# Softmax normalisation folded into the transposes of the second block's attention

### Which function is being tuned?

```python
def _window_attn(q, k, v, sink):
    ...
    scores = jnp.einsum('bnqhgd,bnjhd->bnhgqj', qb, kb).astype(jnp.float32) * (HEAD_DIM ** -0.5)
    ...
    scores = jnp.where(valid[None, :, None, None], scores, NEG_INF)
    ...
    probs = jax.nn.softmax(jnp.concatenate([scores, sink_b], axis=-1), axis=-1)[..., :-1]
    out = jnp.einsum('bnhgqj,bnjhd->bnqhgd', probs.astype(v.dtype), vb)

def _memory_attn(q, km, vm):
    scores = jnp.einsum('bshd,bmhd->bhsm', q, km).astype(jnp.float32) * (HEAD_DIM ** -0.5)
    probs = jax.nn.softmax(scores, axis=-1)
    out = jnp.einsum('bhsm,bmhd->bshd', probs.astype(vm.dtype), vm)
```

### What was edited?

VectorE no longer multiplies the probabilities by the inverse sums; it stops at the reciprocal. ScalarE writes, for each head, two copies of the identity, each row of a copy scaled by the inverse sum of the query on that row. TensorE's `turn` then is an ordinary float32 product of the probabilities with such a scaled identity, and no longer a transpose with the constant identity, so the turned probabilities come out scaled. ScalarE's new step `scaled(u + 1)` stands ahead of `copy(u)` and `exps(u + 2)`. The two sets of scaled identities, used in turn, lie in a tile of `PT` that is free during the mixers.

```diff
-        self.squared = sem("squared")
+        self.squared, self.inverse_ready = sem("squared"), sem("inverse_ready")
+        self.shares = net.PT[:, 23, :].rearrange("p (b t m) -> p b t m", b=2, t=2)
...
         def turn(u):
-            pe.wait_ge(self.prob_ready, u + 1)
+            pe.wait_ge(self.exp_ready, self.exps_before[u + 1])
             if u >= 3:
                 pe.wait_ge(self.turned_copied, u - 2)
+            pe.wait_ge(self.prob_ready, u + 1)
             for kt in range(2):
                 for t in range(2):
-                    last = nc.tensor.transpose(self.turned_bank(u)[:, LAT * kt + P * t:LAT * kt + P * t + P],
-                                               mem.prob[:, u % 4, t, P * kt:P * kt + P], net.const(C_IDENT))
+                    last = nc.tensor.matmul(self.turned_bank(u)[:, LAT * kt + P * t:LAT * kt + P * t + P],
+                                            mem.prob[:, u % 4, t, P * kt:P * kt + P], self.shares[:, u % 2, t, :],
+                                            start=True, stop=True)
             last.then_inc(self.turned, 1)
...
+        def scaled(u):
+
+            act.wait_ge(self.inverse_ready, u + 1)
+            if u >= 2:
+                act.wait_ge(self.turned, u - 1)
+            for t in range(2):
+                last = act.activation(self.shares[:, u % 2, t, :], net.const(C_IDENT), ACT.Copy,
+                                      scale=mem.stat[:, u, 2 + t:3 + t])
+            last.then_inc(self.prob_ready, 1)
+
...
         exps(0)
+        scaled(0)
         exps(1)
         for t in range(2):
             act.wait_ge(self.transformed, t + 3)
             act.activation(mem.spectrum[:, t, :], net.ps[4 + t][:, 0:LAT], ACT.Copy).then_inc(self.transform_taken, 1)
+        scaled(1)
         copy(0)
         exps(2)
...
         for u in range(1, self.N):
+            if u + 1 < self.N:
+                scaled(u + 1)
             copy(u)
             if u + 2 < self.N:
                 exps(u + 2)
...
-            link(nc.vector.reciprocal(total, total))
-            for t in range(2):
-                last = nc.vector.tensor_scalar(mem.prob[:, u % 4, t, :], mem.prob[:, u % 4, t, :],
-                                               mem.stat[:, u, 2 + t:3 + t], None, ALU.mult)
-            last.then_inc(self.prob_ready, 1)
+            nc.vector.reciprocal(total, total).then_inc(self.inverse_ready, 1)
```

### What did one profiled run look like?

The page is one execution under the profiler, slowest core; times in us unless marked ns, Lnnn a source line. Parts: engine busy times, 40 slices in busy tenths (PEclk is TensorE's granted clock), DMA queues, the critical chain, the costliest instruction groups (busy, mean ns, idle before and its releaser), DMA issues. The chain is left out here.

```text
span 2166.0 us, 41984 instructions
## 1 busy us (share of the span) xinstructions
PE 1941.1 (90%) x18072; PEld 1680.1 (78%) x18072; DVE 1215.8 (56%) x2093; ACT 828.2 (38%) x1460; POOL 294.6 (14%) x350
## 2 busy tenths in 40 slices
PE   5998787778789999999999559999898999898997
PEld 4886445767757888888978449999868999768997
DVE  3323757345445743353565657864577765577753
ACT  3321464224223421222334134543365444365432
POOL 2001204401404000002200202101112001111001
PEclk9999896997998999999999759999999999999998
DMA  9232762011042322222332005555414546314543
GB/s 320 80 97 78 236 213 78 4 55 48 4 131 85 98 97 92 86 95 97 110 105 98 0 27 170 176 195 176 136 43 153 194 152 200 115 59 157 181 156 112
DMA packets 249002, 255.03 MB, mean 118 GB/s; under 512 B 6914, under 2 KB 247186, under 8 KB 248690
## 3 DMA queue, kind: packets, MB, share of 16 engines
q1 hardware_dynamic: 247344, 251.19, 36.0%
q0 software_dynamic: 864, 0.98, 0.2%
q10 hardware_dynamic: 610, 0.18, 0.0%
HBM read 251.28 MB, written 1.05 MB: 116 GB/s over the span
## 5 line engine op out<-in xcount | busy, mean ns | idle before, releaser
L529 DVE TENSOR_TENSOR RING_rounded<-RING,SC_rounded 128x1024 fp32r<-128x1024 f32 (+2 forms) x390 | 459.3, 1220 | 278.0 <-ACT SC_rounded L522 277.7
L549 PE MATMUL bank<-OT_rounded,SC_rounded 128*128 128x256 f32 (+1 forms) x1808 | 574.9, 318 | 27.2 <-DVE PT L1268 11.4
L550 PE MATMUL bank<-HT_rounded,SC_rounded 128*128 128x256 f32 (+1 forms) x1808 | 570.9, 316 | 0.0
L551 PE MATMUL bank<-OT_rounded,RING_rounded 128*128 128x256 f32 (+1 forms) x1808 | 569.0, 315 | 0.0
L522 ACT ACTIVATE SC_rounded<-RING 128x1024 fp32r<-128x1024 f32 (+2 forms) x390 | 372.4, 1006 | 322.5 <-DMA RING<-in_l_mlp_w 186.0
L549 PEld LDWEIGHTS bank<-OT_rounded,SC_rounded 128*128 128x128 f32 x1808 | 343.6, 190 | 56.2 <-issue 14.5
L551 PEld LDWEIGHTS bank<-OT_rounded,RING_rounded 128*128 128x128 f32 x1808 | 342.8, 190 | 25.5
L550 PEld LDWEIGHTS bank<-HT_rounded,SC_rounded 128*128 128x128 f32 x1808 | 343.4, 190 | 22.5
L549 PE MATMUL bank<-PT_rounded,SC_rounded 128*128 128x256 f32 (+1 forms) x896 | 277.5, 310 | 5.0 <-DVE RING_rounded L529 5.0
L550 PE MATMUL bank<-PT_rounded,SC_rounded 128*128 128x256 f32 (+1 forms) x896 | 276.5, 309 | 0.0
L551 PE MATMUL bank<-PT_rounded,RING_rounded 128*128 128x256 f32 (+1 forms) x896 | 275.9, 308 | 0.0
(11 more groups left out here) (520 smaller groups left out, 2819.2 us busy)
## 6 DMA issues: line engine op xcount, KB each, us to landing
RING<-in_l_mlp_w SPq DMA_DIRECT2D x64, 1024.0 KB, 5.2
RING<-in_l_mod_w SPq DMA_DIRECT2D x48, 1024.0 KB, 6.7
RING<-in_w_ffn_in SPq DMA_DIRECT2D x44, 1024.0 KB, 5.1
RING<-in_l_w_in SPq DMA_DIRECT2D x25, 1024.0 KB, 5.3
RING<-in_w_ffn_out SPq DMA_DIRECT2D x16, 768.0 KB, 4.3
RING<-in_w_in SPq DMA_DIRECT2D x10, 1024.0 KB, 5.2
RING<-in_w_ffn_out SPq DMA_DIRECT2D x16, 640.0 KB, 4.0
RING<-in_l_w_out SPq DMA_DIRECT2D x8, 1024.0 KB, 5.0
```

Source lines behind the costliest of these rows:

```text
L529: net.nc.vector.tensor_tensor(low, whole, net.high4(s, m)[:, 0:self.w.kts[s], :].bitcast(F32), ALU.subtract).then_inc(self.split_ready, 1)
L549: net.nc.tensor.matmul(bank[:, tokens], high, x_high, start=start, stop=False)
L550: net.nc.tensor.matmul(bank[:, tokens], high, x_low, start=False, stop=False)
L551: return net.nc.tensor.matmul(bank[:, tokens], low, x_high, start=False, stop=stop)
```

### How fast was the old version?

| what | before |
|---|---|
| time, median of 3 runs | 2170.89 us (2169.09 to 2175.52) |
| time of the profiled execution | 2167.82 us |
| its span in the trace | 2166.0 us |
| TensorE matmul busy, whole span | 1941.1 us (90%) |
| VectorE busy | 1215.8 us (56%) |
| ScalarE busy | 828.2 us (38%) |
| transposes of the 12 heads, first layer | from 1567 us on |
| mixers of the second layer | 1879 to 1922 us |

### Faster or slower?

Change in run time: +0.65%.

The changed kernel takes 2184.34 us (median of 5 runs, 2180.91 to 2190.61) against 2170.89 before (5 runs): 13.45 us more. The ratio of the times is 1.0065 with a 95% interval of 1.0045 to 1.0086; it is not the quotient of the two medians, and by it the difference is 14.1 us (9.8 to 18.7). The profiled execution took 2181.16 us, its span 2179.3.

A forecast was written before the change was run, and what follows sets the result against it. The prediction took TensorE's round, almost level with VectorE's chain, to bound the mixers' period: 7.2 us lost in windowed heads plus 0.5 us per layer in memory heads, together plus 8 us, giving 2179 us, between 2170 and 2189.

The forecast's parts named there:

- a longer round of TensorE: Mixers of the two second-block layers: the turn becomes eight passes over 128 columns, the round about 3.1 us instead of 2.65.
- the four added passes: TensorE's turn in each head: four more passes add an estimated 0.45 us.
- price of 0.135 us for a pass: TensorE's turn: a 128-column pass taken as half of a 256-column pass of the weighing, 1.08 us for four.
- sum for a layer: Mixers: eight windowed heads lose 0.45 us each, memory heads plus 0.5 us per layer; together plus 8 us over both layers.
- the memory heads: Heads where VectorE also has rotations: win little, ScalarE's step holds up exponentials and Fourier copies; plus 0.5 us per layer.
- VectorE's gain: Mixers: two scalings of 350 ns leave VectorE's chain, 0.70 us per head, 16.8 over 24 heads; little can shorten the period.
- way to a faster kernel: Score and weighing times mostly stalls that shrink, passes only 0.05 us: period about 2.3 us, time 2164 us; chance of faster 0.09.
- ScalarE's loop: Mixers: exponentials, VectorE's reciprocal, scaled identity, copy, next exponentials become serial, coming near 3 us.
- the price of ScalarE's new activations: ScalarE in each head: two 128x128 activations take 0.56 us by the nearest row.

### Why was the prediction right, and what it missed?

The forecast was 2179 us (2170 to 2189, slower by over 0.3% with a chance of 0.63); measured were 2184.34 us, 13.45 us more than before (14.1 by the ratio of 1.0065, whose interval is 9.8 to 18.7 us). The mechanism that it named for the loss, a longer round of TensorE, was there and made some 8 of the 14.3 us by which the mixers grew. Another 5 us came from a place for which its sum had no term, and the measured time lies inside the range because the range was wide enough for that.

**Main cause.** The change lengthens TensorE's round, and that round sets the period of a head. A turn became eight passes of an ordinary float32 product instead of four transposes, 1.09 us instead of 0.58, and the period went from 2.65 to 3.15 us. With that one part of the change alone, the kernel before took 9.8 us more (ratio 1.0045, interval 1.0027 to 1.0063), and the nine periods from its turn 0 to its turn 9 (turn u is that of head u) took 28.2 us, as in the changed kernel (28.4), against 24.3 before. In the changed kernel TensorE was busy for all of the 28.4 us.

**The prediction's sum for it.** The prediction put the four added passes at 0.45 us; they took 0.50. Its own price of 0.135 us for a pass makes 0.54 for four, or 1.08 for the new turn of eight, which is 0.50 more than 0.58, so the 0.45 does not follow from it. Its sum for a layer was 4.1 us: eight windowed heads at 0.45, and 0.5 for the memory heads. From turn 0 to turn 9 each layer lost 4.2 us, and that this agrees is in part luck. The stretch holds only five periods between windowed heads, which grew by 2.5 us together, while the four periods from turn 0 to turn 4 grew by 1.7 us and not 0.5.

**VectorE's gain was worth nothing in the changed kernel; the forecast was little.** The chain of waits before ran through VectorE, and the change does take its two scalings, 0.70 us per head, from that chain (by the mean of the two records; they overlap, and the pair took 0.62). But TensorE needed 2.65 us per head already. After the change VectorE idles 7.3 us ahead of the eight masks of the second layer, for scores. The prediction's way to a faster kernel, that the score and weighing times were stalls that would shrink, did not come: they kept 1.06 and 1.00 us. With ScalarE's new step kept and the turns put back to transposes (the inverse sums are then left out of the output), two of the nine periods of each layer, which had been 3.00 and 2.83 us before, fell to 2.62 and 2.65, TensorE's round. So VectorE's relief gave 0.56 us per layer where VectorE had been the slower one. The nine periods still took 25.0 us against 24.3 before, since the first period grew from 2.48 to 3.21 us and the later ones to the 2.77 us of ScalarE's loop. No run took VectorE's scaling away without adding work elsewhere, so what that alone would give was not measured.

**ScalarE's loop.** The prediction had it (exponentials, VectorE's reciprocal, scaled identities, copy, next exponentials) serial and near 3 us. With the turns as transposes it came to light: reciprocal, identities, copy, exponentials, sum and reciprocal again in 2.77 us, which was the period of the later windowed heads. In the changed kernel it is hidden in the steady part, where TensorE needs 3.15. The term that was mis-sized is the price of ScalarE's new activations, 281 ns by a copy of the same shape, where they took 395; the pair takes 0.69 us, not 0.56. The Trainium skill's page "ScalarE: Activation LUTs", section "What ACT_TABLE_LOAD costs", gives 186 ns plus 0.833 ns per element for an activation and some 93 ns more for a per-partition operand. An estimate by that page is 386 ns for these (128 elements and one such operand), and the measured 395 ns agree.

**What was missed: the end of the mixers.** The sum had no term for the last two heads. ScalarE rounds weights behind heads 8 and 9, some 2 us each time, and the change puts work that the next turn waits for into the same queue. Before, VectorE scaled while ScalarE rounded, and the last turn started 0.87 us after its reciprocal; now it started 2.70 us after, with TensorE idle for 2.30 us. Turn 9 to turn 11 took 7.3 us instead of 4.8, in both layers 5.0 us of the 14.3 that the mixers grew. When VectorE wrote the identities of just these two heads, that stretch was back at 4.87 us, and the mixers were 5.7 us shorter, 1.5 us of it by the clock (see below). The time of that kernel, 11.9 us over before with an interval of 7.2 to 16.9, is too uncertain to confirm the gain, and the profile is that of its fastest execution.

**The lower clock.** In the profiled execution of the changed kernel the granted clock behind the 2.30 us pause of the second layer was 0.70, then 0.91, and the mixers were 1.46 us longer there than in the first layer, where the clock held at 1.00 behind the same pause. It is a part of the loss in some layers of some executions; how often cannot be said from one profile of each kernel.

**The parts do not add.** The longer turns alone cost 7.1 us in the mixers and ScalarE's step alone 11.2, but together they cost 14.3 (in time 9.8, 12.4 and 14.1 by the ratios). Where TensorE is slower, ScalarE has more room in the steady part and reaches the rounding less late: 0.16 us after turn 9 in the changed kernel, 1.41 with ScalarE's step alone, 0.09 before. With the turns as transposes and the last two heads by VectorE, the kernel was still 6.5 us over before (interval 1.7 to 11.1), and there too ScalarE began rounding 1.41 us after turn 9. The lower clock is in these sums as well: it fell in both layers with ScalarE's step alone, and in one layer of the changed kernel.

**Left open.** Single profiles differ by 3 to 4 us outside the mixers: the stretch ahead of the first layer's mixers was 3.6 us shorter after, that behind the second's 3.2 us longer. Of the latter, a part is the lower clock (0.86 in the 12 us behind the mixers); the rest was not followed up.

### What carries over to other kernels?

Where the engine that the chain of waits names runs almost level with another, add up the other's round before work is taken from the first: here VectorE's 0.70 us per head bought nothing in the changed kernel, and TensorE's 0.50 us were paid in full. A transposition turned into a float32 product for the sake of a free scaling doubled TensorE's records for it here (eight instead of four), so count on a gain only where TensorE has that time to spare. And work that moves to another engine also moves into that engine's order: look at what stands ahead of it at the end of the loop, where a lead built up earlier is spent, not at the busy share (ScalarE's was 38%).

### What did the runs show of the hardware?

- An ordinary float32 product of a 128x128 operand with 128 columns stood as two records, eight for four products, at 0.136 us apart on average (1.09 us for eight); the float32 transposes were 0.145 us apart (0.58 us for four). A single pass of the product thus cost about as much as a whole transpose.
- A 128x128 copy on ScalarE took 281 ns with a constant scale and 395 ns with a scale per partition (from PSUM in the first case, from SBUF in the second).
- TensorE's granted clock fell behind pauses at the end of the mixers, to 0.50 over one stretch of 3.67 us, the lower of the two levels (1.2 of 2.4 GHz). That was with ScalarE's step alone, in the first layer: the engine had idled 2.49 us before turn 10, the products behind that turn then already ran slower (four of the weighing in 1.97 us instead of 1.08), and it idled 1.85 us more before turn 11. After the same idle times the clock fell in one layer and not in the other in two of the kernels: in the changed kernel (longest idle time 2.30 us, fell in the second layer), and with the turns as transposes and the last two heads by VectorE (longest 1.09 us, fell in the first). The Trainium skill's page "TensorE: Matmul & The Clock Gate", section "What's actually happening", says that the clock has only these two levels and that the point of its changes varies from run to run. The stretch at 0.50 agrees with the first; for the second there is only one profile of each kernel here, in two of which the layers differ after the same idle times.
